# Attention over cached pages: key and score products joined, value products turned round, rope scores in two row strips

**Profile.** The page is one execution under the profiler, slowest core; times in us unless marked ns, Lnnn a source line. Parts: engine busy times, 40 slices in busy tenths (PEclk is TensorE's granted clock), DMA queues, the critical chain, the costliest instruction groups (busy, mean ns, idle before and its releaser), DMA issues.

```text
span 1564.8 us, 19947 instructions
## 1 busy us (share of the span) xinstructions
PE 1498.6 (96%) x6400; PEld 1039.4 (66%) x6400; DVE 738.9 (47%) x1446; ACT 461.5 (29%) x1013; POOL 258.7 (17%) x494
## 2 busy tenths in 40 slices
PE   7988889999998999999999888899999999999999
PEld 5656646666776777777766566566668667777776
DVE  1345658888514444430014466688883254444200
ACT  1236335545214111110012363454541141111100
POOL 2000244332022000001100002443320220000000
PEclk9999889999989999999999998899998899999999
DMA  6430424333035334333443204333320354333332
GB/s 247 121 98 0 186 87 120 105 93 104 1 121 167 121 122 123 122 103 123 149 134 112 82 33 170 96 116 100 106 75 28 118 170 121 121 124 122 113 111 94
DMA packets 83626, 174.46 MB, mean 111 GB/s; under 512 B 12641, under 2 KB 51074, under 8 KB 82626
## 3 DMA queue, kind: packets, MB, share of 16 engines
q1 hardware_dynamic: 73872, 163.55, 32.6%
q0 software_dynamic: 9504, 9.19, 2.0%
q10 hardware_dynamic: 146, 0.44, 0.1%
HBM read 166.84 MB, written 6.29 MB: 111 GB/s over the span
## 4 chain that ended last, share of the span: by engine, by line
PE 87%; DVE 7%; ACT 3%; issue 2%; POOL 1%; DMA 1%; SPq 0%; DVEq 0%
PE bank L444 35%; PE bank L786 14%; PE bank L1018 12%; PE bank L887 4%; PE bank L817 4%; PE bank L790 3%; PE bank L793 2%; PE bank L864 1%; ACT area L1574 1%; ACT area L1566 1%; PE bank L673 1%; PE bank L530 1%; POOL xg L1917 1%; PE bank L1003 1%; PE bank L479 1%
## 5 line engine op out<-in xcount | busy, mean ns | idle before, releaser
L444 PE MATMUL bank<-xg,slot 128*128 128x320 f32 x2048 | 558.6, 434 | 9.5 <-DMA slot<-in_weights 9.0
L444 PEld LDWEIGHTS bank<-xg,slot 128*128 128x128 f32 x2048 | 389.1, 190 | 174.4 <-DMA slot<-in_weights 9.0
L1782 ACT ACTIVATE sq<-bank 128x512 f32<-128x512 f32 x256 | 151.8, 593 | 172.4 <-PE bank L786 165.7
L1374 DVE TENSOR_REDUCE small<-sq 128x8 f32<-128x512 f32 x256 | 169.3, 682 | 63.4 <-ACT sq L1782 61.0
L1018 PE MATMUL bank<-area,slot 128*128 128x320 f32 x704 | 189.8, 432 | 0.0
L1018 PEld LDWEIGHTS bank<-area,slot 128*128 128x128 f32 x704 | 133.8, 190 | 55.7
L1930 POOL DMA_DIRECT2D krT<-in_cache_r x256 | 127.7, 499 | 226.9 <-issue 221.1
L1574 ACT ACTIVATE area<-area 128x336 f32<-128x336 f32 (+4 forms) x112 | 63.3, 567 | 334.1 <-DVE area L1523 300.8
L786 PE MATMUL bank<-wuk_nat,area 128*128 128x512 f32 x320 | 145.3, 597 | 0.0
L1466 DVE TENSOR_TENSOR x<-x,bank 128x320 f32<-128x320 f32 x48 | 23.4, 488 | 253.6 <-PE bank L1018 174.8
L1917 POOL TENSOR_SCALAR xg<-x,par 128x320 f32<-128x320 f32 x48 | 58.5, 1226 | 272.4 <-DVE x L1466 266.6
(11 more groups left out here) (324 smaller groups left out, 1746.8 us busy)
## 6 DMA issues: line engine op xcount, KB each, us to landing
slot<-in_weights SPq DMA_DIRECT2D x216, 512.0 KB, 3.6
area<-in_cache SPq DMA_DIRECT2D x160, 128.0 KB, 2.1
kept<-in_cache SPq DMA_DIRECT2D x96, 128.0 KB, 2.1
slot<-in_weights SPq DMA_DIRECT2D x18, 384.0 KB, 4.2
krT<-in_cache_r POOLq DMA_DIRECT2D x256, 16.0 KB, 2.0
xg<-in_ssd_t SPq DMA_DIRECT2D x2, 1024.0 KB, 4.7
area<-in_ssd_n SPq DMA_DIRECT2D x2, 1024.0 KB, 13.4
hs_out<-area POOLq DMA_DIRECT2D x2, 1024.0 KB, 4.1
```

Of the source, the lines that this page charges most:

```text
L444: last = mm(out[:, 0:T], w[:, k, :], xg[:, k, :], start=(k == 0), stop=(k == KD - 1))
L1374: dve.tensor_reduce(ssk[:, t % 2, 8 * j:8 * j + 8], ksq[k % 3], AX.X, ALU.add).then_inc(V.fire(on["k_summed"]), 1)
L1782: f(ksq[k % 3], b[:, :].rearrange("p (h d) -> p h d", h=HEADS), ACT.Square).then_inc(A.free("key", l, t, j), 1)
```

**Timings so far.**

| what | value |
|---|---|
| median of 3 runs | 1566.42 us (1559.74 to 1617.56) |
| profiled execution | 1566.49 us, span 1564.8 us |
| busy in the span: TensorE, VectorE, ScalarE, GpSimd | 96%, 47%, 29%, 17% |
| busy for key products (L786), ScalarE's squares (L1782), VectorE's sums of squares (L1374) | 233.7, 151.8, 169.3 us |
| one square, one sum of squares | 593 ns, 682 ns |
| VectorE's sum over a sequence's probabilities (L1418) | 2021 ns |
| one start of a rope transfer on GpSimd (L1930) | 499 ns, 256 of them |

**Reference program.**

```python
def mla_keys(c, w_uk, kn_g):
    return rms_norm(jnp.einsum('blc,chd->blhd', c, w_uk), kn_g)

def mla_scores(q_nope, q_rope, k_nope, kr):
    s = (jnp.einsum('bqhd,bkhd->bhqk', q_nope, k_nope, preferred_element_type=jnp.float32)
         + jnp.einsum('bqhr,bkr->bhqk', q_rope, kr, preferred_element_type=jnp.float32))
    return s * (MLA_QK ** -0.5)
...
    def page_step(carry, pages):
        m, l, acc = carry
        c = lat_cache[layer, pages]
        kr_p = kr_cache[layer, pages]
        s = mla_scores(q_nope, q_rope, mla_keys(c, w_uk, kn_g), kr_p)
        m_new = jnp.maximum(m, jnp.max(s, axis=-1))
        p = jnp.exp(s - m_new[..., None])
        corr = jnp.exp(m - m_new)
        l = l * corr + jnp.sum(p, axis=-1)
        acc = acc * corr[..., None] + jnp.einsum('bhqk,bkc->bhqc', p, c.astype(jnp.float32))
        return (m_new, l, acc), None
```

**Modification.**

- Key weights and the queries of a sequence stand side by side in one tile (`wkq`), so that one product over four heads, 4 x 72 = 288 columns, gives keys and raw scores; a page takes two of them, one into each half of a pair of banks. GpSimd copies each sequence's queries into the tile, in turn to the left and to the right of each head's weights.
- ScalarE copies the raw scores, 64 columns a page, out of the banks ahead of its square, and a group's rope scores too. VectorE works on the copies, in place.
- The rope scores of a group are two products, each with 64 of the 128 rows as operand, into the two banks of the group's last page.
- In the value products the probabilities (64 columns) are stationary and the tokens stream, 129 columns with a column of ones that gives the sum. Even and odd pages go to the two 64-row halves of the bank. ScalarE copies the result out, and two more products (`cache_fold`) add the halves and turn them. VectorE's sum over the probabilities is gone.
- A group's rope rows come in one indirect transfer in place of four.

```diff
-PAGE_COLS = 2 * P
+
+PAGE_COLS = 2 * P + 4
...
-        self.t = [ctx.enter_context(nc.psum_tensor(f"bank{b}", [P, 512], F32)) for b in range(8)]
+        self.pair = [ctx.enter_context(nc.psum_tensor(f"pair{i}", [P, 1024], F32)) for i in range(3)]
+        self.t = [self.pair[b // 2][:, 512 * (b % 2):512 * (b % 2) + 512] for b in range(6)]
+        self.t += [ctx.enter_context(nc.psum_tensor(f"bank{b}", [P, 512], F32)) for b in (6, 7)]
...
-        wuk_nat = sb("wuk_nat", 512)
+
+        wkq = sb("wkq", 640)[:].rearrange("p (h c) -> p h c", h=HEADS)
...
+        rope_sc = [sq_t[:, 2048 + 256 * i:2304 + 256 * i] for i in range(2)]
...
-        banks = Banks(nc, ctx, {"proj": [0, 1, 2], "score": [3, 4], "mix": [5, 6, 7]})
+        banks = Banks(nc, ctx, {"proj": [0, 1, 2], "score": [3, 4], "mix": [5, 6, 7], "late": [6, 7]})
...
                 s, g = t // GROUPS, t % GROUPS
                 i, there = group_fill(l, t)
                 pe.wait_ge(pages_here[i], there)
+                at = 8 * (s % 2)
+                if g == 0:
+                    pe.wait_ge(*on["q_slot"].at(l, s + 1))
                 for j in range(4):
-                    b = banks.open("proj", "key", l, t, j)
-                    pe.wait_ge(*banks.before("key", l, t, j))
-                    mm(b[:, :], pgroup[i][:, j, 0:P], wuk_nat[:, :], **F).then_inc(banks.full("key", l, t, j), 1)
-                b = banks.open("score", "sc", l, t)
-                pe.wait_ge(*banks.before("sc", l, t))
-                for j in range(4):
-                    mm(b[:, 64 * j:64 * j + 64], pgroup[i][:, j, 0:P], qt[:, :, NQ * s:NQ * s + NQ], **F)
-                n = l * NB * GROUPS + t
-                pe.wait_ge(krT_here[n % KR_GROUPS], 64 * (n // KR_GROUPS + 1))
-                mm(b[:, TP:2 * TP], krT[n % KR_GROUPS][:, :], qrep[:, :, :, NQ * s:NQ * s + NQ]
-                   .rearrange("p j h q -> p (j h) q"), **F).then_inc(banks.full("sc", l, t), 1)
+                    k = 4 * t + j
+                    pair = banks.pair[k % 3]
+                    if k >= 3:
+                        pe.wait_ge(*on["key_free"].at(l, k - 2))
+                    else:
+                        pe.wait_ge(*banks.drained(2 * k))
+                        pe.wait_ge(*banks.drained(2 * k + 1))
+                    page = pgroup[i][:, j, 0:P]
+                    mm(pair[:, 0:288], page, wkq[:, 0:4, at:at + 72], **F)
+                    last = mm(pair[:, 512:800], page, wkq[:, 4:8, at:at + 72], **F)
+                    if j == 3:
+                        n = l * NB * GROUPS + t
+                        pe.wait_ge(krT_here[n % KR_GROUPS], 16 * (n // KR_GROUPS + 1))
+                        for half in range(2):
+                            rows = slice(64 * half, 64 * half + 64)
+                            last = mm(pair[:, 512 * half + 288:512 * half + 416], krT[n % KR_GROUPS][rows, :],
+                                      qrep[rows, 2 * half:2 * half + 2, :, NQ * s:NQ * s + NQ]
+                                      .rearrange("p j h q -> p (j h) q"), **F)
+                    last.then_inc(on["key_full"].sem, 1)
...
             def cache_values(l, s):
 
                 pe.wait_ge(*on["s_exp"].at(l, s + 1))
-                b = banks.open("mix", "pv", l, s)
+                b = banks.open("late", "pv", l, s)
                 pe.wait_ge(*banks.before("pv", l, s))
-                for j in range(PAGES):
-                    i = (s * GROUPS + j // 4) % PGROUPS
-                    mm(b[:, 0:64], pgroup[i][:, j % 4, P:2 * P], prob[s % 2][:, j, :], start=(j == 0), stop=False)
-                mm(b[:, 0:64], c_tok[0:TS, 2, :], prob[s % 2][0:TS, PAGES, :], start=False, stop=True)
-                pe.wait_ge(*on["s_sum"].at(l, s + 1))
-                mm(b[:, 64:P], cc("ones"), sls, **F).then_inc(banks.full("pv", l, s), 1)
+                for j in range(STILES):
+                    i, r = (s * GROUPS + j // 4) % PGROUPS, 64 * (j % 2)
+                    tokens = pgroup[i][:, j % 4, P:2 * P + 1] if j < PAGES else c_new
+                    last = mm(b[r:r + 64, 0:P + 1], prob[s % 2][:, j, :], tokens, start=(j < 2), stop=(j >= PAGES - 1))
+                last.then_inc(banks.full("pv", l, s), 1)
+
+            def cache_fold(l, s):
+
+                pe.wait_ge(*banks.emptied("pv", l, s))
+                b = banks.open("late", "po", l, s)
+                pe.wait_ge(*banks.before("po", l, s))
+                mm(b[:, 0:64], pacc[s % 2][:, 0:P], cc("fold"), **F)
+                mm(b[:, 64:P], pacc[s % 2][:, P:P + 1].broadcast_to([P, P]), cc("fold"), **F).then_inc(banks.full("po", l, s), 1)
 
             def cache(l):
-                for t in range(NB * GROUPS + 6):
+                pe.wait_ge(on["c_pad"].sem, 1)
+                for t in range(NB * GROUPS + 7):
                     if t < NB * GROUPS:
                         cache_group(l, t)
 
                     if t == NB * GROUPS + 1:
+                        pe.wait_ge(*on["key_free"].at(l, NB * PAGES))
                         values_out_prompt(l)
                     if t == NB * GROUPS + 2:
                         pe.wait_ge(*on["mix_ssd"].at(l))
                         pe.wait_ge(*on["mix_gla"].at(l))
                         mixed_out_prompt(l, 0)
-                    if t == NB * GROUPS + 5:
-                        for m in range(1, EARLY):
-                            mixed_out_prompt(l, m)
+                    if t in (NB * GROUPS + 5, NB * GROUPS + 6):
+                        mixed_out_prompt(l, t - NB * GROUPS - 4)
...
+                    if t % 4 == 2 and 0 <= t // 4 - 2:
+                        cache_fold(l, t // 4 - 2)
...
-                dve.wait_ge(*banks.emptied("key", l, t, j))
+                dve.wait_ge(*on["key_free"].at(l, k + 1))
...
 
                 s, g = t // GROUPS, t % GROUPS
                 dve.wait_ge(*on["key_rs"].at(l, 1 + t + 1))
-                if s >= 2 and g == 0:
-                    dve.wait_ge(*on["s_exp"].at(l, s - 1))
-                b = banks.of("sc", l, t)
-                dve.wait_ge(*banks.filled("sc", l, t))
                 out = score[s % 2][:, 4 * g:4 * g + 4, :]
-                TTO(out.rearrange("p t (h q) -> p (t h) q", h=HEADS),
-                    b[:, 0:256].rearrange("p (c q) -> p c q", q=NQ), spread(rsk[:, t % 2, :], 2, NQ),
-                    ALU.mult).then_inc(V.step(), 1)
-                dve.wait_ge(*V.last)
-                TTO(out, out, b[:, 256:512].rearrange("p (t c) -> p t c", t=4),
-                    ALU.add).then_inc(V.free("sc", l, t), 1)
+                flat = out.rearrange("p t (h q) -> p (t h) q", h=HEADS)
+                TTO(flat, flat, spread(rsk[:, t % 2, :], 2, NQ), ALU.mult).then_inc(V.step(), 1)
+                dve.wait_ge(*V.last)
+                TTO(out, out, rope_sc[t % 2].rearrange("p (t c) -> p t c", t=4), ALU.add).then_inc(V.fire(on["scored"]), 1)
...
-            def cache_sum(l, s):
-                dve.wait_ge(*on["s_exp"].at(l, s + 1))
-                dve.tensor_reduce(sls, prob[s % 2].rearrange("p t c -> p c t"), AX.X, ALU.add).then_inc(V.fire(on["s_sum"]), 1)
-
             def cache_out(l, s):
-                b = banks.of("pv", l, s)
-                dve.wait_ge(*banks.filled("pv", l, s))
+                dve.wait_ge(*V.last)
+                b = banks.of("po", l, s)
+                dve.wait_ge(*banks.filled("po", l, s))
                 dve.reciprocal(srl, b[:, 64:P]).then_inc(V.step(), 1)
                 dve.wait_ge(*V.last)
                 TTO(olat[:, :, TP + NQ * s:TP + NQ * s + NQ], b[:, 0:64].rearrange("p (h q) -> p h q", h=HEADS),
-                              srl.rearrange("p (h q) -> p h q", h=HEADS), ALU.mult).then_inc(V.free("pv", l, s), 1)
+                              srl.rearrange("p (h q) -> p h q", h=HEADS), ALU.mult).then_inc(V.free("po", l, s), 1)
...
             def cache_group(l, t):
 
+                s, at = t // GROUPS, 8 * (t // GROUPS % 2)
                 for j in range(4):
-                    if t < NB * GROUPS:
-                        k = 4 * t + j
-                        b = banks.of("key", l, t, j)
-                        act.wait_ge(*banks.filled("key", l, t, j))
-                        act.wait_ge(*on["k_summed"].at(l, 1 + max(0, k - 2)))
-                        f(ksq[k % 3], b[:, :].rearrange("p (h d) -> p h d", h=HEADS),
-                          ACT.Square).then_inc(A.free("key", l, t, j), 1)
+                    k = 4 * t + j
+                    if s >= 2 and k % PAGES == 0:
+                        act.wait_ge(*on["s_exp"].at(l, s - 1))
+                    act.wait_ge(*on["key_full"].at(l, k + 1))
+                    b = banks.pair[k % 3][:].rearrange("p (a c) -> p a c", a=2)
+                    b4 = b[:, :, 0:288].rearrange("p a (h c) -> p a h c", h=4)
+                    copy(score[s % 2][:, k % PAGES, :].rearrange("p (a h q) -> p a h q", a=2, h=4),
+                         b4[:, :, :, 64 * (s % 2):64 * (s % 2) + NQ]).then_inc(A.step(), 1)
```

(117 more changed lines are left out.)

8 lines of the change are left out of this document (4 added, 4 removed).

**Forecast.** TensorE bounds the cached pages: 24.0 us a sequence falls to near 21, plus 0.6 of waits, 21.6. Sixteen sequences at 2.4 saved are 38, ends give back 2: 1566 - 38 + 2 = 1530 us, between 1506 and 1550.

**Outcome.** Change in run time: -3.2%.

| | before | after |
|---|---|---|
| median | 1568.77 us (4 runs) | 1515.85 us (1509.41 to 1519.69, 4 runs) |
| ratio | | 0.9677, 95% interval 0.9617 to 0.9737: faster |
| profiled execution, span | 1566.49, 1564.8 us | 1515.41, 1513.6 us |
| mean granted clock of TensorE, profiled execution | 0.966 | 0.976 |

One run of before at 1617.56 us was disturbed and is not in the ratio. The measured time lies in the forecast range (1506 to 1550), 14 us under the forecast of 1530.

The account below looks back on a forecast made before the run.

Parts of the forecast that it names:

- Key and score joined: Cached pages: two products of 288 columns cost about 0.97 us a page against 1.07, saving 1.6 us a sequence.
- Values with overlap: Cached value products: passes in separate column strips overlap, some 2.2 us a sequence against 3.7 one after another, saving 1.4.
- eight passes of 512 columns in 1.93 us: Profile row of the kernel before, taken as evidence that separate column strips overlap: 0.43 us each would be 3.4.
- Rope in strips taken as even: Rope scores of each group, about 0.5 us: less streaming balanced by a change of strip, so no gain or loss.
- Waits of 0.6 us a sequence: Cached pages: three buffers join the engines and VectorE's maximum and shift come in bursts, adding 0.6 us to near 21.
- ScalarE at 18.5 us a sequence: Cached pages: from 12.4 us, sixteen small copies at up to 0.27, four rope copies of about 0.4 and one eviction.
- The fear behind it: Cached pages: ScalarE takes over, up to 25 us a sequence, about 1585 us; slower by over 2% given 0.06.
- Ends of the stage: End of each cached-page stage, with one more step, gives back about 1 us; the total adds 2.

**Why the prediction was right, and where it was right by luck.**

The forecast was 1530 us, 36 less than before, with a range from 1506 to 1550; the kernel takes 1515.85 us, a ratio of 0.9677 (0.9617 to 0.9737). The main cause of the gain is what was forecast: TensorE set the time in the stage of the cached pages, busy for all of the 24.0 us of a sequence, and a sequence now takes 21.42. Both halves of the change carry it. With the value products left in one 64-row strip of the bank, so that neighbours can't overlap, the kernel took 1546.55 us; with key and score products apart again 1539.01 us; against 1515.85 us.

- **Key and score joined: forecast 1.6 us a sequence, right.** Taken apart again, a group of four pages took 4.91 us in place of 4.50, which is 1.64 a sequence. A score product of 64 columns had taken 0.104 us a pass, the time of 124 columns at the 0.84 ns of a key pass; as part of a product of 288 columns, its columns cost what they stream.
- **Values with overlap: forecast 2.2 us a sequence, measured 2.13, but from a misread row.** I took the overlap from eight passes of 512 columns in 1.93 us, against 0.43 us each. The granted clock there was 0.50 (212 to 220 us), at which a pass would take about 0.85; and the products went to four strips, not two. At full clock the same eight passes take 1.07 us in the kernel after. So that row showed four strips at three or four times the pace of one, and I read it as fewer than two. Two strips then ran two passes every 110 ns where one strip ran one, and 34 passes took 2.13 us where they took 3.66 in one strip, so the two mistakes cancelled and the right number was luck. With the values left in one strip the kernel took 1546.55 us: the overlap is about 24 us of the gain. Without it the exchanged products and the fold would have cost 4.16 us a sequence, against the 4.24 of values and sum before. The Trainium skill, "TensorEngine Tiling (Array Packing)", section "When to Use Tiling", recommends this exchange of stationary and streamed operand with two column tiles when the streamed side has 64 columns or less; the traces agree, with two passes every 110 ns in place of one.
- **Rope in strips taken as even: wrong by about 0.13 us a group.** The four passes in row strips start later by 0.09 us and delay the next product by 0.10: 0.62 us from page to page, where the two passes of 256 columns took 0.49. The passes overlapped in pairs, but each pair took 0.21 us, as long as two in a row; why stays open. The Trainium skill, "TensorEngine Tiling (Array Packing)", section "Key Properties", says that a change of tiling mode, not of tile, drains TensorE. The gaps of 0.09 and 0.10 us fit it, and they are gone with the products over all rows. A group then takes 4.33 us in place of 4.50, but the kernel 1518.40 us, no gain.
- **Waits of 0.6 us a sequence: measured 0.39, for a reason I had not named.** Nearly all come at one place, TensorE's transpose of the maxima, which it reaches one group after the last page that VectorE must take in. In the timelines of TensorE, group and wait together are 4.89 us in the changed kernel (4.50 and 0.39) and 4.90 with the rope scores over all rows (4.33 and 0.57), and there is no wait where key and score products apart make a group 4.91. A path of fixed length thus runs beside one group: ScalarE's copies and square of the last page, VectorE's sum, two operations on the scores and the maximum, which alone takes 2.03 us. Whatever shortens that group lengthens the wait, and a second copy of each page's scores, which lengthens the path, made the wait 0.94 us. This is read from the traces; moving the transpose was not tried.
- **ScalarE at 18.5 us a sequence: measured 15.0.** The copies took 0.22 us, not up to 0.27, and busy times of neighbours overlap, so lengths don't add up to busy time. The fear behind it, that ScalarE's additions could set the pace, was sound in part: a second copy of each page's scores, 3.5 us by its own lengths, made the kernel 16.8 us slower at 1532.62 us, with ScalarE busy for 18.0 us of 22.6.
- **Ends of the stage: forecast 2 us given back, measured 3.9.** Sixteen sequences at 2.58 us are 41.3 us, where 38 were forecast; the stage and its end got 37.4 shorter. In each layer TensorE waits 2.50 us at the end, where it waited 1.12.
- **Nothing was forecast for the clock: it gave the rest, about 14 us.** Of 51.2 us between the spans, 37.4 lie in the cached pages and their end, about the 36 that the sum gave; 13.8 lie in stretches whose large products did not change. TensorE ran at 1.2 GHz in more places before: from 208 to 220 us and in both layers' output projections, where afterwards only one was slow. By span times mean granted clock, an estimate of the time at full clock, seven runs of before are at 1510.7 to 1514.4 us and all four of after at 1475.4 to 1477.3, 36 apart. The mean clock was 0.963 to 0.969 in seven runs of before and 0.972 to 0.979 in four of after, so this is not the luck of one run. The drop in the output projections comes within 2 us of a wait of TensorE, but such waits stand in both kernels (0.91 us before, 0.98 after, ahead of the sample tokens' value products), so why it fell less often afterwards stays open. That the forecast came out 14 us too long is this term, which it did not have. The Trainium skill, "TensorE: Matmul & The Clock Gate", section "What's actually happening", says that how many products run cold, at the lower clock, differs from run to run of one kernel; here too the clock of the four runs after spans 0.972 to 0.979, worth 10 us.

The indirect transfer of rope rows had no part in the time: in neither kernel did TensorE wait for the rope rows in this stage, and GpSimd had time to spare.

**What to carry to other kernels.**

Where TensorE sets the time, look for products with fewer streamed columns than stationary ones: with 128 stationary columns a pass of 64 streamed ones took 0.104 us here, as long as 124 would, and joining them to a neighbour with the same stationary operand, or exchanging the operands and alternating two column strips, takes that time back. The exchange alone, in one strip, brought next to nothing. Before a duration is carried from one stretch to another, read the granted clock of both. And when one engine gets faster, find the fixed path that runs beside it: here the next 0.17 us taken from a group, by rope scores over all rows, came back as 0.18 us of waiting.

**What the runs showed of the hardware that was not expected.**

- Two 64-column strips in alternation, writing to the two 64-row halves of a bank, started two passes of 129 columns every 110 ns, 7 ns apart, against one every 110 ns in one strip: double the pace, over 32 passes.
- Two 64-row strips of the stationary operand paid nothing for four passes of 128 columns. They overlapped in pairs, but a pair took 0.21 us, so the four took 0.43 us and 0.19 us around them; over all rows four such passes took 0.43 us, one after another, and nothing around them.
- Span times mean granted clock is steady to 0.2% in the kernel after (1475.4 to 1477.3 us over four runs), while the measured times spread over 10 us. For the kernel before it stays within 3.7 us over seven runs, where the times spread over 5.9.
